# Attention one item deeper and bias tables moved into the first block of a hybrid decoder step

## The chip, the cores and the metric

The kernel runs on one core of one Trainium2 chip. The metric is the device time of one launch in microseconds (us), the median over several runs. Five engines work side by side: TensorE (PE, matrix products), VectorE (DVE), ScalarE (ACT), GpSimd (POOL) and SyncE (SP). Here POOL and SP only issue transfers: POOL those of the weights, SP all others.

## The reference

One inference step of a decoder with 2 layers, width 1024. It has 256 prompt tokens and 8 sequences that decode 8 tokens each, so 320 tokens in all, in float32. One layer is, cut to what matters:

```
x  = LN(a*x + 0.5*swiglu(x, ffn1))                  # 1024 -> 2816 -> 1024
q,k,v,g = split(x @ w_in)                           # three mixers share one projection
ya = rms(retention(qa, ka, va, state)) * silu(ga)
yb = dilated window attention, 4 heads, bias table  # decode: 8 x (up to 1024 cached keys, 768 kept)
yc = rms(softmax1(...) - lambda*softmax2(...)) @ v  # differential, 4 heads; decode: 8 x 1024 paged keys
x  = LN(a*x + [ya,yb,yc] @ w_out)
x  = LN(a*x + cross_attention(x, 256 memory tokens) @ w_xo)   # 4 heads of 256
x  = LN(a*x + 0.5*swiglu(x, ffn2))
```

Softmax is exp(s - max) divided by its sum. The bias of a score is a table value picked by the distance of query and key; the table is the same in both layers.

## The kernel before

All products with weights are taken as three products of rounded and remainder parts (`three`, L549 to L551). Weights come through `ring`, four places of 1 MB, filled by POOL; `w_used` says when a place is free. In the FFN, ACT rounds a weight chunk to `w_high` (L993), DVE makes `w_low` (L1245), PE multiplies. A chunk (`ffn_in`, 22 of them) is 48 matmuls of 320 columns.

**Setup.** SP loads the bias inputs, then `x`, then small inputs. PE multiplies the bias table with a one-hot matrix (L525), DVE adds a mask to make `brow`, SP writes `brow` to HBM and reads it back shifted as `hank`, `hank_d`, `hank_w`. POOL's first weight load waits for the write of `brow`. PE turns the shifted rows into tables (L530, L535 to L543) and DVE copies these out (L1215 to L1223). Only then does DVE go on to `low_x` (L1260) and `low_weights` (L1245), and PE to its first FFN chunk. The inputs of all this lie in `hid`, which that chunk's results will fill.

**Attention** is a list of items. `MIXER` has 16: `diff_dec` 0, `win_pro` 0, `win_pro` 1, `diff_dec` 1, `win_pro` 2, `diff_dec` 2, `win_pro` 3, `diff_dec` 3, and then `diff_pro` and `win_dec` by turns, 0 to 3. `CROSS` has 8: `cross_dec` and `cross_pro` by turns. A `_dec` item takes two of the eight decode sequences, a `_pro` item one head of the prompt. The steps of an item are: `scores` (PE), `maxima` (DVE adds the bias and takes the largest), `exponentials` (ACT, with the sums), `normalise` (DVE divides), `transposes` (PE, in up to three batches, each copied to `pT` by ACT's `copies`), `values` (PE), `outputs` or `own_heads` (DVE). Each engine has its own order written out; PE's is

```
scores(first, first)
for i in range(first, end):
    if i + 1 < end:
        scores(i + 1, first)
    transposes(i, first)
    if i > first and ITEMS[i - 1][0] == "cross_dec":
        own_heads(i - 1, first)
    values(i, first)
```

**Keys and values of decode items** come from HBM by SP, 4 MB for a `diff_dec` (16 pages), 3 MB for a `win_dec`, 4 MB for a `cross_dec`. Item n of a kind lies in `cache` if n is even and in `ring` if it is odd. There is no third place, so each load waits until `values` of the decode item two before it has read the place: `diff_dec` n waits for `diff_dec` n-2, `win_dec` 0 and 1 for `diff_dec` 2 and 3, `win_dec` n for n-2, `cross_dec` 0 for `win_dec` 2, `cross_dec` 2 and 3 for `cross_dec` 0 and 1. In `diff_pair`, `win_pair` and `cross_pair` this is one line each:

```
sp.wait_ge(o_psum.sem, o_psum.upto(l, after("diff_dec", g - 2)))
sp.wait_ge(o_psum.sem, o_psum.upto(l, after(*(("diff_dec", g + 2) if g < 2 else ("win_dec", g - 2)))))
sp.wait_ge(xv_psum.sem, xv_psum.upto(l, g - 1))
```

`scores` of a decode item begins with `entries_in`, PE's wait for that load. The lines of the trace are: `scores` L723 (`diff_dec`), L732 (`win_dec`), L748 (`cross_dec`), L753 (`cross_pro`); `transposes` L518; `values` L806 (both `_dec` kinds of the mixer), L825 (`cross_dec`), L833 (`cross_pro`); `own_heads` L844; loads L407 (pages), L412 (whole entries).

Of the kernel before, what the change touches and what calls it, by code (L numbers as in the profile page):

```python
# [78 lines left out]
NB = sum(BATCHES)  # L79

# [23 lines left out]
def build(nc, a, o):  # L104
    ctx = ExitStack()
    with ctx:
# [30 lines left out]
        sb("high_pad", [P, 64])  # L137
        bias_pro = sb("bias_pro", [P, NH, 256])
# [3 lines left out]
        bias_wn = sb("bias_wn", [P, 4, NS])  # L142
        decay = sb("decay", [P, HX, 256])
        decay_s = sb("decay_s", [NS, HX, NS])
        qdec = sb("qdec", [P, HX, 4, NS])
# [16 lines left out]
        stat = sb("stat", [P, 2, 16])  # L162
        small = sb("small", [P, 64])
# [58 lines left out]
        onehot = hflat[0:NBUCKET, 0:NU]  # L222
        counts = hflat[0:NH, 1288:1288 + NU]
        brow = hflat[0:NH, 2576:2576 + NU]
        hank_d = hflat[0:32, 3864:3864 + 1032]
        hank_w = hflat[0:32, 4896:4896 + 1032]
        rel = hflat[0:NBUCKET, 5928:5936]
        selJ = hflat[:, 5936:6064]
        sel_d = hflat[0:32, 6064:6192]
        sel_w = hflat[0:32, 6192:6320]  # L230
        mask_d = hflat[:, 6832:6864].rearrange("p (g b) -> p g b", g=4)
        mask_w = hflat[:, 6864:6896].rearrange("p (g b) -> p g b", g=4)
        lamv = hflat[:, 6320:6320 + 256].rearrange("p (l v d) -> p l v d", l=L, v=4)
        lamt = hflat[:, 6576:6576 + 128]
        lconst = hflat[:, 6704:6704 + 8]
# [49 lines left out]
        p_done = signal("p_done", NI)  # L285
# [71 lines left out]
        def wait_apart(eng, name, awaited, value):  # L357
# [10 lines left out]
        CONSTS = [(decay[:], "decay"), (decay_s[:], "decay_s"), (qdec[:], "qdec"),  # L368
                  (kmask[:], "kmask"), (kdec[:], "kdec"), (cos[:], "cos"), (sin[:], "sin"),
# [6 lines left out]
        def _(sp):  # L376
            for dst, name in BIAS:
                sp.dma_start(dst, a[name]).then_inc(bias_in, 16)
            sp.dma_start(xT[:], a["x"]).then_inc(x_in, 16)
# [9 lines left out]
            for dst, h0 in ((hank_d, HX), (hank_w, 0)):  # L389
                src = bass.AP(a["brow"].tensor, h0 * NU, [[NU, HX], [1, DT], [1, 1032]])  # L390
                sp.dma_start(dst, src).then_inc(hank_in, 16)
            for dst, name in CONSTS:
                sp.dma_start(dst, a[name]).then_inc(const_in, 16)
            sp.wait_ge(const_in, 16 * len(CONSTS))
# [88 lines left out]
        def _(pool):  # L483
            pool.wait_ge(brow_out, 16)
# [29 lines left out]
        def _(pe):  # L514
# [8 lines left out]
            for i in range(3):  # L523
                w = min(512, NU - 512 * i)
                last = mm(ps[0:NH, i, 0:w], rel, onehot[:, 512 * i:512 * i + w], start=True, stop=True)  # L525
            last.then_inc(set_pe, 1)
            pe.wait_ge(small_in, 16 * (len(SMALL) + 2))
            pe.wait_ge(hank_in, 16 * 3)
            for h in range(NH):
                last = mm(ps[:, 3 + h // 2, 256 * (h % 2):256 * (h % 2) + 256], selJ, hank[:, h, :],  # L530
                          start=True, stop=True)
            last.then_inc(set_pe, 1)


            mm(ps[:, 0, :], sel_d, hank_d[:, 0:512], start=True, stop=True)  # L535
            mm(ps[:, 1, :], sel_d, hank_d[:, 512:1024], start=True, stop=True)
            mm(ps[:, 2, 0:DT], sel_d, hank_d[:, 1024:1032], start=True, stop=True).then_inc(set_pe, 1)
            pe.wait_ge(set_dve, 4)

            mm(ps[:, 0, 0:256], sel_w, hank_w[:, 0:512].rearrange("p (a c) -> p a c", c=16)[:, :, 0:8],  # L540
# [1267 lines left out]
```

## Time and profile before

| | |
|---|---|
| median of 3 runs | 2061.14 us (2060.66 to 2064.3) |
| the profiled execution | 2063.47 us, its span 2061.8 us |
| PE busy | 1820.7 us (88% of the span) |
| DVE, ACT, POOL busy | 942.4, 667.1, 114.7 us |
| mean granted TensorE clock | 0.911 of full |
| mixer attention, layer 0 | 392.3 to 507.5 us of the span, PE busy 80.1 of the 116 us from 392 to 508 |
| cross attention, layer 0 | 687 to 745 us |
| FFN of layer 0, 51 to 100 us | 337 matmuls of PE, so 7.0 us for a chunk of 48; DVE busy 23.6 of the 49 us |

The span is that of the recorded instructions; the execution's own time is 1.7 us longer. Starts in the rows below are microseconds from the span's start. PE is busy nearly all the time in the FFNs and the projections; the idle time sits in the setup, in the two attentions of each layer and in the norms.

### The profile page before, as it was taken

Reading aid. Unit: us, or ns where it says so; the run is one execution under the profiler, and the core shown is the slowest. Engines: PE = TensorE matmul, PEld = TensorE weight load, DVE = VectorE, ACT = ScalarE, POOL = GpSimd, SP = SyncE. Lnnn points to the kernel's source line nnn. Section 1 sums busy time; section 2 is a strip of 40 time slices with the busy share of each in tenths; the row PEclk is TensorE's granted clock in tenths of the full one; section 3 lists DMA queues with packets and bytes.
Section 4 is the critical chain, followed back from the end, with each engine's and each line's share of the span. In section 5 each row is a group of like instructions: output and inputs, shape, how many; then the busy total and the mean of one; then the engine's idle time right before and its main releaser. Section 6 shows DMA issues by size and latency. Waiting matters only on the chain.

```text
span 2061.8 us, 29810 instructions
## 1 busy us (share of the span) xinstructions
PE 1820.7 (88%) x12246; PEld 1637.2 (79%) x12246; DVE 942.4 (46%) x1506; ACT 667.1 (32%) x911; POOL 114.7 (6%) x220
## 2 busy tenths in 40 slices
PE   3999999877898877999979999997788896799997
PEld 2999988644786667999969999884467774699997
DVE  3455353434454345554355543543436443545534
ACT  1333233223233223432234322422322341334323
POOL 0000100000000000000100001000000000000010
PEclk8999999877798998999989999997778988899998
DMA  5443453467244632443424434535653436234432
GB/s 182 143 142 131 143 204 136 156 243 285 85 143 141 245 143 82 145 160 114 161 94 142 158 117 156 202 123 200 264 203 117 149 140 245 82 123 142 143 128 82
DMA packets 61836, 319.33 MB, mean 155 GB/s; under 512 B 7866, under 2 KB 10298, under 8 KB 36650
## 3 DMA queue, kind: packets, MB, share of 16 engines
q0 software_dynamic: 31104, 205.53, 29.1%
q1 hardware_dynamic: 30634, 112.40, 14.7%
q8 instruction: 73, 1.20, 0.2%
q14 instruction: 25, 0.20, 0.0%
HBM read 307.12 MB, written 10.79 MB: 154 GB/s over the span
## 4 chain that ended last, share of the span: by engine, by line
PE 82%; DVE 9%; ACT 3%; DMA 3%; issue 2%; SPq 0%; ACTq 0%; DVEq 0%; POOLq 0%
PE ps L549 20%; PE ps L551 19%; PE ps L550 19%; PE ps L518 6%; PE ps L643 3%; PE ps L645 3%; PE ps L644 3%; PE ps L806 3%; DMA ring<-in_ckv 1%; DVE bn L1287 1%; PE ps L723 1%; DVE arena L1436 1%; PE ps L833 1%; DMA cache<-in_ckv 1%; DVE w_low L1245 1%
## 5 line engine op out<-in xcount | busy, mean ns | idle before, releaser
L549 PE MATMUL ps<-x_high,w_high 128*128 128x320 f32 x1408 | 439.6, 312 | 20.0 <-DVE w_low L1245 13.0
L550 PE MATMUL ps<-x_low,w_high 128*128 128x320 f32 x1408 | 438.6, 312 | 0.0
L551 PE MATMUL ps<-x_high,w_low 128*128 128x320 f32 x1408 | 438.5, 311 | 0.0
L993 ACT ACTIVATE w_high<-ring 128x2048 fp32r<-128x2048 f32 (+1 forms) x152 | 256.7, 1691 | 492.5 <-PE ps L551 479.2
L1245 DVE TENSOR_TENSOR w_low<-ring,w_high 128x2048 fp32r<-128x2048 f32 (+1 forms) x152 | 305.5, 2011 | 160.9 <-ACT w_high L993 160.7
L549 PEld LDWEIGHTS ps<-x_high,w_high 128*128 128x128 f32 x1408 | 267.8, 190 | 20.6 <-issue 13.9
L550 PEld LDWEIGHTS ps<-x_low,w_high 128*128 128x128 f32 x1408 | 267.7, 190 | 0.0
L551 PEld LDWEIGHTS ps<-x_high,w_low 128*128 128x128 f32 x1408 | 267.5, 190 | 0.0
L1252 DVE TENSOR_TENSOR m_low<-ring,m_high 128x1024 fp32r<-128x1024 f32 x112 | 137.0, 1224 | 193.9 <-ACT m_high L1036 193.9
L549 PE MATMUL ps<-h_high,w_high 128*128 128x320 f32 x704 | 220.0, 312 | 6.2 <-DVE h_low L1273 6.2
L490 POOL DMA_DIRECT2D ring<-in_w x216 | 114.5, 530 | 1909.0 <-PE ps L551 1304.3
L551 PE MATMUL ps<-h_high,w_low 128*128 128x320 f32 x704 | 217.6, 309 | 0.0
L550 PE MATMUL ps<-h_low,w_high 128*128 128x320 f32 x704 | 217.4, 309 | 0.0
L1036 ACT ACTIVATE m_high<-ring 128x1024 fp32r<-128x1024 f32 x112 | 118.3, 1059 | 295.2 <-PE ps L551 164.9
L1269 DVE TENSOR_TENSOR gate<-gate,ps 128x320 f32<-128x320 f32 x88 | 42.9, 488 | 274.3 <-PE ps L551 274.3
L549 PEld LDWEIGHTS ps<-h_high,w_high 128*128 128x128 f32 x704 | 132.2, 188 | 7.2 <-DVE h_low L1273 7.2
L550 PEld LDWEIGHTS ps<-h_low,w_high 128*128 128x128 f32 x704 | 132.2, 188 | 0.0
L551 PEld LDWEIGHTS ps<-h_high,w_low 128*128 128x128 f32 x704 | 132.1, 188 | 0.0
L549 PE MATMUL ps<-x_high,m_high 128*128 128x320 f32 x384 | 125.8, 328 | 4.0 <-DVE x_low L1576 4.0
L550 PE MATMUL ps<-x_low,m_high 128*128 128x320 f32 x384 | 123.5, 322 | 0.0
L551 PE MATMUL ps<-x_high,m_low 128*128 128x320 f32 x384 | 123.4, 321 | 0.0
L518 PE MATMUL ps<-ident,tok 128*128 128x128 f32 (+1 forms) x228 | 68.0, 408 | 48.8 <-ACT tok L1050 31.4
(270 smaller groups left out, 2530.0 us busy)
## 6 DMA issues: line engine op xcount, KB each, us to landing
ring<-in_w POOLq DMA_DIRECT2D x152, 1024.0 KB, 5.1
ring<-in_w POOLq DMA_DIRECT2D x64, 704.0 KB, 4.3
cache<-in_dkv SPq DMA_DIRECT2D x64, 256.0 KB, 5.7
ring<-in_dkv SPq DMA_DIRECT2D x64, 256.0 KB, 4.3
cache<-in_ckv SPq DMA_DIRECT2D x8, 2048.0 KB, 10.2
ring<-in_ckv SPq DMA_DIRECT2D x8, 2048.0 KB, 7.8
cache<-in_wkv SPq DMA_DIRECT2D x8, 1536.0 KB, 7.8
ring<-in_wkv SPq DMA_DIRECT2D x8, 1536.0 KB, 7.9
```

Of the source, the lines that this page charges most:

```text
L490: pool.dma_start(ring[:, r, 0:n], a[name][bass.ds(l * (a[name].shape[0] // L) + idx, 1)].rearrange("a p c -> (a p) c")).then_inc(w_ready[r ...
L518: return nc.tensor.transpose(out, in_, ident[0:in_.shape[0], 0:in_.shape[0]])
L549: mm(out, wh, xh, start=first, stop=False)
L550: mm(out, wh, xl, start=False, stop=False)
L551: return mm(out, wl, xh, start=False, stop=last)
L643: mm(out, xh, wh[:, c], start=first, stop=False)
L644: mm(out, xh, wl[:, c], start=False, stop=False)
L645: last = mm(out, xl, wh[:, c], start=False, stop=end)
L993: fn(w_high[:, pos % 2, 0:n], ring[:, pos % RING, 0:n], ACT.Copy).then_inc(hi_w.sem, 1)
L1036: fn(m_high[place][:, q % 2, :], ring[:, pos % RING, 1024 * (q % 2):1024 * (q % 2) + 1024], ACT.Copy)\
L1245: V.tensor_tensor(w_low[:, pos % 2, 0:n], ring[:, pos % RING, 0:n], w_high[:, pos % 2, 0:n].bitcast(F32), ALU.subtract).then_inc(lo_w.sem, 1)
L1252: V.tensor_tensor(m_low[place][:, q % 2, :], ring[:, pos % RING, 1024 * (q % 2):1024 * (q % 2) + 1024], m_high[place][:, q % 2, :].bitcast ...
```

## The change

The change does three things.

In attention every engine works one item further ahead. PE issues `scores(i + 2)` and `transposes(i + 1)` ahead of `values(i)`. The PSUM banks of scores go by kind (0 to 2 decode, 3 and 4 prompt), and transposes alternate between banks 5 and 6. The wait for `tm_dve` moves behind the first two `scores`.

For decode items `normalise` only takes the reciprocal of the sum, into one of four columns `weights`; the probabilities stay undivided, `transposes` waits for the exponentials alone, and the division is a second factor in the mask product of `outputs` and `own_heads`.

In the setup, POOL no longer waits for `brow`, `x` is loaded first, and the bias work moves: the rows behind the first `low_weights`, the tables into the FFN of layer 0 around chunk 20 of 22. Their inputs lie in other tensors now, among them the places of `decay`, `decay_s` and `qdec`, which SP loads (`LATE`) once the tables are made.

The head of the file, and SyncE's queue:

```diff
+DECODE = [k[-3:] == "dec" for k, _ in ITEMS]
+PROMPTS = [DECODE[:i + 1].count(False) for i in range(NI)]
+SCORES_AT = [0 if d else 3 for d in DECODE]
```

```diff
         def _(sp):
+            sp.dma_start(xT[:], a["x"]).then_inc(x_in, 16)
             for dst, name in BIAS:
                 sp.dma_start(dst, a[name]).then_inc(bias_in, 16)
-            sp.dma_start(xT[:], a["x"]).then_inc(x_in, 16)
...
             for dst, name in CONSTS:
                 sp.dma_start(dst, a[name]).then_inc(const_in, 16)
-            sp.wait_ge(const_in, 16 * len(CONSTS))
+            sp.wait_ge(set_pe, 3)
+            sp.wait_ge(set_dve, 4)
+            for dst, name in LATE:
+                sp.dma_start(dst, a[name]).then_inc(const_in, 16)
+            sp.wait_ge(const_in, 16 * len(CONSTS + LATE))
```

GpSimd's queue:

```diff
         @block.gpsimd
         def _(pool):
-            pool.wait_ge(brow_out, 16)
             for l in range(L):
```

TensorE:

```diff
+            def prompt_bias():
+                pe.wait_ge(small_in, 16 * (len(SMALL) + 2))
+                pe.wait_ge(hank_in, 16 * 7)
+                for h in range(NH):
+                    last = mm(ps[:, 4 + h // 2, 256 * (h % 2):256 * (h % 2) + 256], selJ, hank[:, h, :],
+                              start=True, stop=True)
+                last.then_inc(set_pe, 1)
+            def decode_bias():
+                pe.wait_ge(set_dve, 3)
+                mm(ps[:, 4, :], sel_d, hank_d[:, 0:512], start=True, stop=True)
+                mm(ps[:, 5, :], sel_d, hank_d[:, 512:1024], start=True, stop=True)
+                mm(ps[:, 6, 0:DT], sel_d, hank_d[:, 1024:1032], start=True, stop=True)
+                mm(ps[:, 6, 256:512], sel_w, hank_w[:, 0:256],
+                   start=True, stop=True)
+                mm(ps[:, 7, :], sel_w, hank_w[:, 256:768], start=True, stop=True)
+                mm(ps[:, 6, DT:2 * DT], sel_w, hank_w[:, 768:776], start=True, stop=True).then_inc(set_pe, 1)
...
                     for j in range(whole, NF):
+                        if l == 0 and u == 0 and j == whole:
+                            prompt_bias()
                         chunk(j, 0)
+                        if l == 0 and u == 0 and j == whole:
+                            decode_bias()
                     pe.wait_ge(gate_done.sem, gate_done.upto(l, NF * (u + 1)))
...
                 def scores(i, first):
                     kind, n = ITEMS[i]
-                    b0 = 3 * (i % 2)
-                    if i - 2 >= first:
+                    b0 = SCORES_AT[i]
+                    before = [j for j in range(first, i) if DECODE[j] == DECODE[i]]
+                    if before:
                         s = m_done if kind[:5] != "cross" else e_done
-                        pe.wait_ge(s.sem, s.upto(l, i - 1))
+                        pe.wait_ge(s.sem, s.upto(l, before[-1] + 1))
...
                 def transposes(i, first):
                     kind, n = ITEMS[i]
                     p = prob[i % 2]
-                    wait_apart(pe, "pe", p_done.sem, p_done.upto(l, i + 1))
+                    if DECODE[i]:
+                        pe.wait_ge(e_done.sem, e_done.upto(l, i + 1))
+                    else:
+                        pe.wait_ge(p_done.sem, p_done.upto(l, PROMPTS[i]))
                     for b in range(BATCHES[i]):
-                        if i > first or b:
-                            wait_apart(pe, "pe", t_done.sem, t_done.upto(l, BEFORE[i] + b))
+                        turn = BEFORE[i] + b
+                        if turn >= BEFORE[first] + 2:
+                            pe.wait_ge(t_done.sem, t_done.upto(l, turn - 1))
+                        bank = 5 + turn % 2
...
-                def attention(first, end):
+                def attention(first, end, before_transposes=None):
                     scores(first, first)
+                    scores(first + 1, first)
+                    if before_transposes:
+                        before_transposes()
+                    transposes(first, first)
                     for i in range(first, end):
-                        if i + 1 < end:
-                            scores(i + 1, first)
-                        transposes(i, first)
+                        if i + 2 < end:
+                            scores(i + 2, first)
                         if i > first and ITEMS[i - 1][0] == "cross_dec":
                             own_heads(i - 1, first)
+                        if i + 1 < end:
+                            transposes(i + 1, first)
                         values(i, first)
...
-                pe.wait_ge(tm_dve.sem, tm_dve.upto(l, 9))
                 pe.wait_ge(q_built.sem, q_built.upto(l, 1))
-                attention(0, len(MIXER))
+                def rows_out():
+                    pe.wait_ge(tm_dve.sem, tm_dve.upto(l, 9))
+                attention(0, len(MIXER), rows_out)
```

ScalarE:

```diff
-            act.wait_ge(set_dve, 2)
-            fn(small[:, 4:8], small[:, 0:4], ACT.Exp).then_inc(set_act, 1)
...
                 def attention(first, end):
                     exponentials(first)
+                    exponentials(first + 1)
                     for i in range(first, end):
                         copies(i)
-                        if i + 1 < end:
-                            exponentials(i + 1)
+                        if i + 2 < end:
+                            exponentials(i + 2)
```

VectorE:

```diff
+            def bias_rows():
+                dve.wait_ge(bias_in, 16 * len(BIAS))
+                dve.wait_ge(set_pe, 1)
+                V.tensor_tensor(brow, banks(4, 0, NH, NU), counts, ALU.add).then_inc(set_dve, 1)
...
+            def decode_bias():
+                dve.wait_ge(set_pe, 3)
+                V.tensor_copy(bias_dd[:], banks(4, 0, P, PAST))
+                V.tensor_tensor(view(bias_dn[:, 0, 0:1], [[DT, 32], [1, DT]]), view(ps[:, 6, 0:1], [[0, 32], [1, DT]]),
+                                view(mask_d[:, 0, 0:1], [[1, 32], [0, DT]]), ALU.add)
+                V.tensor_copy(bias_wd[:], banks(6, 0, P, 1024)[:, 256:1024])
+                V.tensor_tensor(view(bias_wn[:, 0, 0:1], [[DT, 32], [1, DT]]), view(ps[:, 6, DT:DT + 1], [[0, 32], [1, DT]]),
+                                view(mask_w[:, 0, 0:1], [[1, 32], [0, DT]]), ALU.add).then_inc(set_dve, 1)
...
+                    if DECODE[i]:
+                        w = weights[:, turn(i):turn(i) + 1]
+                        link(V.reciprocal(w, st[:, 8:9]))
+                        if kind == "diff_dec":
+                            link(V.tensor_tensor(w, w, sign, ALU.mult))
+                        return
                     link(V.reciprocal(st[0:r1, 12:12 + k], st[0:r1, 8:8 + k]))
-                    if kind == "diff_dec":
...
                     if kind == "diff_dec":
-                        last = V.tensor_tensor(view(own_d[n], [[P, 2], [1, P]]), view(ps[:, 7, 0:1], [[0, 2], [1, P]]),
-                                               view(heads_d, [[P, 2], [1, P]]), ALU.mult)
+                        last = V.scalar_tensor_tensor(view(own_d[n], [[P, 2], [1, P]]), view(ps[:, 7, 0:1], [[0, 2], [1, P]]),
+                                                      weight, view(heads_d, [[P, 2], [1, P]]), ALU.mult, ALU.mult)
...
                 def attention(first, end):
                     maxima(first)
+                    maxima(first + 1)
                     normalise(first)
                     for i in range(first, end):
                         if i + 1 < end:
-                            maxima(i + 1)
-                        elif end == NI:
+                            normalise(i + 1)
+                        if i + 2 < end:
+                            maxima(i + 2)
+                        elif i + 1 == end and end == NI:
                             low_half(H_XO)
                             low_half(H_XO + 1)
                         if i > first and ITEMS[i - 1][0] == "cross_dec":
...
                             own_heads(i)
                         else:
                             outputs(i)
-                        if i + 1 < end:
-                            normalise(i + 1)
                 def retention():
...
                 low_weights(0, 0)
+                if l == 0:
+                    bias_rows()
                 low_weights(0, 1)
+                if l == 0:
+                    lambdas()
                 dve.wait_ge(x_act.sem, x_act.upto(l, 0))
                 V.tensor_copy(cur[:], params[:, bass.ds(l, 1), :].rearrange("p a c -> p (a c)"))
                 V.tensor_copy(curg[:], subg[:, bass.ds(l, 1), :].rearrange("p a c -> p (a c)")).then_inc(cur_done.sem, 1)
                 wait_apart(dve, "dve", cur_done.sem, cur_done.upto(l, 1))
                 ffn_gate(0, POS_FFN1)
+                if l == 0:
+                    dve.wait_ge(const_in, 16 * len(CONSTS + LATE))
                 ready, after = ffn_out(0)
                 norm(0, 0.5, ready, None, after, lambda: low_half(H_FM))
                 low_half(H_FM + 1)

```

`own_heads` changes as `outputs` does. `prompt_bias` of DVE is the copy to `bias_pro` as it was, `lambdas` the short chain that makes lambda, with ACT's `Exp` behind its second `high_weights`. `hank_w` is read back in five pieces instead of one. SP's list of loads is otherwise as it was, and so are the three waits of the key and value loads quoted above.

## Rows read from the trace of the kernel before

**Rows 1.** The page, its part on the chain that ended last, by engine.
```profile
PE 82%; DVE 9%; ACT 3%; DMA 3%; issue 2%; SPq 0%; ACTq 0%; DVEq 0%; POOLq 0%
```

**Rows 2.** Timeline of the setup: start, duration, engine, line, operation.
```profile
2.20 0.36 SPq L379 DMA_DIRECT2D xT<-in_x  x1
...
10.38 2.34 ACT L979 ACTIVATE x_high<-xT 128x2560 fp32r<-128x2560 f32 x1
...
13.56 2.54 POOL L490 DMA_DIRECT2D ring<-in_w  x4 [12.98 <-DMA bias_rows<-hid]
...
23.67 1.91 ACT L993 ACTIVATE w_high<-ring 128x2048 fp32r<-128x2048 f32 x1 [10.84 <-DMA ring<-in_w]
...
27.29 5.15 PE L530 MATMUL ps<-tok,hid 128*128 128x256 f32 x16 [18.22 <-DMA hid<-bias_rows]
...
40.14 3.02 DVE L1260 TENSOR_TENSOR x_low<-xT,x_high 128x640 fp32r<-128x640 f32 x4
43.08 4.48 DVE L1245 TENSOR_TENSOR w_low<-ring,w_high 128x2048 fp32r<-128x2048 f32 x2
...
45.42 0.64 PE L549 MATMUL ps<-x_high,w_high 128*128 128x320 f32 x1 [6.58 <-DVE w_low L1245]
```

**Rows 3.** Waits of PE from 392 to 508 us: total, times, longest.
```profile
PE ps L518 <- DVE arena L1436: 12.0, 9, 2.9
```

**Rows 4.** Timeline of DVE, just ahead of the mixer attention of layer 0.
```profile
392.31 1.88 DVE L1359 COPY hid<-ps 128x512 f32<-128x512 f32 x3 [3.70 <-PE ps L645]
```

**Rows 5.** Chain that ended last, mixer attention of layer 0: start, duration.
```profile
394.40 2.87 PE ps L723 x24
...
406.21 3.75 PE ps L806 x72
...
413.95 3.02 PE ps L723 x24
...
425.57 4.19 PE ps L806 x72
429.77 2.01 PE ps L723 x24
...
440.77 3.49 PE ps L806 x72
...
468.27 3.01 PE ps L806 x56
...
504.13 3.41 PE ps L806 x56
```

**Rows 6.** Timeline of SyncE's queue, two of its load groups.
```profile
410.13 8.50 SPq L407 DMA_DIRECT2D cache<-in_dkv  x16
...
444.33 1.16 SPq L412 DMA_DIRECT2D cache<-in_wkv  x2
```

**Rows 7.** Windows: stretch, busy us of each engine, clock, DMA share, GB/s.
```profile
423.00:424.00 1.00, 1.00 (x4) 0.64 (x4) 0.00 (x0) 0.00 (x0) 0.00 (x0) 0.50 0.13 47
...
453.00:454.00 1.00, 0.81 (x4) 0.41 (x2) 0.00 (x0) 0.15 (x1) 0.00 (x0) 0.50 0.21 86
...
743.00:744.00 1.00, 0.41 (x1) 0.00 (x0) 0.56 (x1) 0.00 (x0) 0.00 (x0) 0.68 0.00 0
```

**Rows 8.** Chain that ended last, cross attention of layer 0.
```profile
694.82 1.93 PE ps L748 x32
698.95 1.98 PE ps L833 x8
...
704.02 1.97 PE ps L825 x16
706.37 12.26 DMA ring<-in_ckv
...
727.95 1.97 PE ps L825 x16
```

**Rows 9.** Timeline of PE, the last `values` of that attention.
```profile
739.65 3.75 PE L833 MATMUL ps<-arena,hid 128*128 128x256 f32 x8 [6.54 <-DVE x_low L1473]
```

More of the change, by code:

```diff
@@ L162, in build @@
         stat = sb("stat", [P, 2, 16])
+        weights = sb("weights", [P, 4])
         small = sb("small", [P, 64])
@@ L220, in build @@
         qxT = fm[:, :, 0:256]
[L222 to L235, printed above, removed]
+        rows = nc.alloc_sbuf_tensor_at("bias_scratch", [P, 3 * NU + 8], F32, offset=bias_at)
+        onehot = rows[0:NBUCKET, 0:NU]
+        counts = rows[0:NH, NU:2 * NU]
+        brow = rows[0:NH, 2 * NU:3 * NU]
+        rel = rows[0:NBUCKET, 3 * NU:3 * NU + 8]
+        hanks = nc.alloc_sbuf_tensor_at("hank_scratch", [32, 1032], F32, offset=decay_at)
+        hank_d = hanks[:, :]
+        misc = nc.alloc_sbuf_tensor_at("set_scratch", [P, 840], F32, offset=qdec_at)
+        selJ = misc[:, 0:128]
+        sel_d, sel_w = misc[0:32, 128:256], misc[0:32, 576:704]
+        mask_d = misc[:, 256:288].rearrange("p (g b) -> p g b", g=4)
+        mask_w = misc[:, 288:320].rearrange("p (g b) -> p g b", g=4)
+        lamv = misc[:, 320:576].rearrange("p (l v d) -> p l v d", l=L, v=4)
+        lamt = misc[:, 712:840]
+        lconst = misc[:, 704:712]
+        hank_w = tflat[0:32, 2048:2824]
         hank = tflat[:, 0:2048].rearrange("p (h c) -> p h c", h=NH)
@@ L524, in _ @@
                 w = min(512, NU - 512 * i)
-                last = mm(ps[0:NH, i, 0:w], rel, onehot[:, 512 * i:512 * i + w], start=True, stop=True)
+                last = mm(ps[0:NH, 4 + i, 0:w], rel, onehot[:, 512 * i:512 * i + w], start=True, stop=True)
             last.then_inc(set_pe, 1)
[L527 to L540, printed above, removed]
-               start=True, stop=True)
-            mm(ps[:, 1, :], sel_w, hank_w[:, 512:1024], start=True, stop=True)
-            mm(ps[:, 2, 0:DT], sel_w, hank_w[:, 1024:1032], start=True, stop=True).then_inc(set_pe, 1)
-            pe.wait_ge(set_dve, 5)
+            def prompt_bias():
[14 more added lines that the diff above has]
+                mm(ps[:, 6, DT:2 * DT], sel_w, hank_w[:, 768:776], start=True, stop=True).then_inc(set_pe, 1)
             for l in range(L):
@@ L780, in transposes @@
                                 for kb in range(2):
[L781 removed]
+                                    last = tr(ps[:, bank, 256 * kb + P * qb:256 * kb + P * qb + P],
                                               p[:, 256 * qb + P * kb:256 * qb + P * kb + P])
@@ L784, in transposes @@
                             for c in range(3):
-                                last = tr(ps[:, 6, P * c:P * c + P], p[:, P * c:P * c + P])
+                                last = tr(ps[:, bank, P * c:P * c + P], p[:, P * c:P * c + P])
                         last.then_inc(t_psum.sem, 1)
@@ L996, in _ @@
                 high_weights(0, 1)
+                if l == 0:
+                    act.wait_ge(set_dve, 2)
+                    fn(small[:, 4:8], small[:, 0:4], ACT.Exp).then_inc(set_act, 1)
                 act.wait_ge(cur_done.sem, cur_done.upto(l, 1))
@@ L1281, in ffn_gate @@
                     for j in range(whole, NF):
+                        if l == 0 and u == 0 and j == whole:
+                            prompt_bias()
                         chunk(j, 0)
+                        if l == 0 and u == 0 and j == whole:
+                            decode_bias()
                 def statistics(half):
```

112 lines of the change are left out of this document (54 added, 58 removed).

## The prediction

> **What bounds the kernel now.** I read the page first: PE makes 82% of the chain that ended last [rows 1], so only time in which PE stands, or work put onto it, moves the end. Where it stands I took from the timeline of the setup and from the chain inside the attentions.
>
> In the setup PE's first FFN matmul starts at 45.42, and the row names `w_low` as what it waited for. Going back: `w_low` follows `x_low` at 40.14, which follows DVE's bias copies, which wait for L530 at 27.29. The weights, sent for only at 13.56, reach ACT at 23.67 [rows 2]. So the bias tables hold the first block back for some 20 us.
>
> In the mixer attention PE stands 12.0 us in 9 waits for DVE's division (L1436) [rows 3], 1.3 us each. The rest is waits of under a microsecond between a transpose and its copy.
>
> Then the question of what a deeper pipeline triggers. `diff_dec` 0 ends its `values` at 409.96 (406.21 + 3.75) [rows 5], and SP sends for `diff_dec` 2 at 410.13, taking 8.50 us to issue the 16 pages [rows 6]. Traffic is down to a share of 0.13 in the window from 423 on [rows 7], so the load is in at 423.1: 13.2 us after `values`. Its `scores` start at 429.77 [rows 5], with 6.6 us to spare. A `win_dec` load is sent for at 444.33 [rows 6] and leaves a share of 0.21 in the window from 453 [rows 7]: in at 453.2, 8.9 us. In cross attention nothing is spare: the load on the chain from 706.37 runs 12.26 us [rows 8], which with its trigger I take as 12.7 us from `values`. These loads are not waited for, or hardly, because `values` of item n-1 comes ahead of `scores` of item n+1 (counting decode items). That is the order which the change turns round.
>
> **Part 1: setup.** `x` is sent for first, about 1.3 us earlier than its 2.20, and ACT, ready for it by its row at 10.38 less the 1.3 us of its table load, had it at 9.1 [rows 2], 6.9 us after issue. Alone it would now be in at 7.8; beside four weight loads that start at the same time I take 9.5, at worst 13. From there: table load 1.3, `x_high` 2.34, then on ACT `w_high` 1.91 while DVE does `x_low` in 3.02, then half of the 4.48 for two `w_low` [rows 2]: 9.5 + 3.6 + 3.0 + 2.2 = 18.3, with gaps 18.5. PE starts 26.9 us sooner (28.6 at best, 23.4 at worst). DVE's `brow` and the lambda chain come behind the first `w_low` and lie beside PE's first chunk.
>
> The bias products don't vanish, they move into PE's full stretch at chunk 20. L530 took 5.15 us for 16 records [rows 2], 0.32 each; at the rate of L833, 8 records of the same 256 columns in 1.98 [rows 8], they take 4.0. The window and differential tables are seven such widths, 14 records: 3.5 to 4.5. I take the faster rate, the FFN being at full clock: 7.5 us in all, 9.6 at the other. DVE's table copies lie beside PE: a chunk takes PE 7.0 us and DVE is busy for about half of it (the table of the profile before); if that cover were gone they would cost some 5 us. `LATE` is sent for in chunk 21 and is waited for by DVE ahead of `ffn_out`, while PE has the rest of that chunk and the first output block, over 10 us together; I cost it at nothing, and at a few microseconds if it is late. Setup: -26.9 + 7.5 = -19.4 us (-21.1 to -13.8).
>
> **Part 2: mixer attention.** PE no longer waits for the copies at 392.31 [rows 4], so `scores` start 2.1 us sooner than 394.40, and the first transposes miss the 1.3 us of division [rows 3]. First `values` end: 409.96 - 3.4 = 406.6.
>
> From there the loads set the time. `scores(i + 2)` of `diff_dec` 2 stands on PE ahead of `values` of `diff_dec` 1, and it waits for the load that `values` of `diff_dec` 0 released. Behind it are queued the transposes of the prompt item and those `values`, which release the next load. So each load starts only when the one before has landed and been computed on. One period is load + `scores` + prompt transposes + `values`. The items between are some 5 us of work inside the 13.2 or 8.9 us; PE stands the rest.
>
> `scores` take 2.01 us at full clock and 3.02 at half, `values` 3.49 to 4.19 (`diff_dec`) and 3.01 to 3.41 (`win_dec`) [rows 5]; prompt transposes 0.55 to 0.85 and `win_dec` scores 1.9 to 2.7, estimates by size. Three cases:
> - clock full: 13.2 + 2.0 + 0.55 + 3.5 = 19.25 twice, then 8.9 + 1.9 + 0.55 + 3.5 = 14.85, then 14.35 three times, then 5.5 for the last three steps: 406.6 + 101.9 = 508.5.
> - half throughout: 21.25 twice, 16.65, 15.85 three times, 6.0: 519.3.
> - half for `scores` and transposes, near full for `values`: 20.55 twice, 15.95, 15.45 three times, 5.9: 515.9.
>
> Before, the last `values` end at 507.54 (504.13 + 3.41) [rows 5]. The cases are +1.0, +11.8 and +8.4 us. After standing 6.54 us PE took 3.75 us for a group [rows 9] that takes 1.98 elsewhere [rows 8], half speed, and its clock came back, to a mean of 0.68, in the window from 743 [rows 7], four microseconds after it had begun. `scores` and transposes fill about that time, so I take the third case.
>
> The Trainium skill speaks against this change here: "TensorE: Matmul & The Clock Gate", section "HAM oscillation — how this bites in real kernels", says that a wait for a transfer between short bursts of matmuls sends the clock back to half, so that each burst starts slow. By it the time is that of the third case; without it, that of the first. Rows 9 agree for a wait of another cause.
>
> **Part 3: cross attention.** Now `scores` of `cross_dec` 1, at 694.82 [rows 8] as before (that load hangs on weights, not on attention), come ahead of `values` of `cross_dec` 0: 694.8 + 1.93 + 0.65 + 1.97 = 699.3. Then twice load + `scores` + transposes + `values`: at full clock 12.7 + 4.55 = 17.25, in the middle case 12.7 + 2.9 + 1.1 + 1.97 = 18.67, at half 19.6. Then `scores` and `values` of the prompt items, `own_heads`, two transposes and the last `cross_dec` values: 9.2 us (up to 11). The last `values` end at 743.0, 745.9 or 750.5 instead of 729.94 (727.95 + 1.97) [rows 8]: +13.1, +16.0 or +20.6. What follows, the `w_xo` load and the last prompt `values`, hangs on this point and shifts with it.
>
> **Part 4: division in the mask product.** It takes 0.8 us of DVE off each `diff_dec`, ahead of PE. Its gain is in part 2; once PE waits for loads it hides.
>
> **Sum.** Per layer 8.4 + 16.0 = 24.4, twice 48.8, less 19.4: +29.4 us. The profiled span of 2061.8 (own time 2063.47, 2.3 us over the median) becomes 2091.2, and the median 2061.14 becomes 2090.5.
>
> **The rivals.**
> - Clock stays up: same waits, no half speed. 2 x 14.1 - 19.4 = +8.8: 2070. For it: cross attention ran at full speed through its short waits [rows 8]. Against: rows 9, and the new waits are 5 to 8 us. With the best setup 2068.
> - Clock half for all of it: 2 x 32.4 - 19.4 = +45.4: 2106.5.
> - Loads land sooner (faster): in the new order each load runs alone, with PE mostly still. Eight loads per layer stand in the chain, sixteen in all, so it turns at 29.4 / 16 = 1.8 us less per load; at 3 us less it gives 2061.1 + 29.4 - 48 = 2042.5. Against: the `cross_dec` load moved 4.2 MB in its 12.26 us, and the 16 pages are 8.50 us of issue alone.
> - Loads are hidden anyway and the pipeline gives what its order promises: 2061 - 19.4 - 42 = 2000, if of the 36 us that PE stands in a mixer attention (116 less 80.1) some 15 are left. It would need `values` to release loads earlier than the code says.
>
> **How the numbers follow.** Middle case 0.52, clock up 0.18, clock half 0.15, loads sooner 0.09 and hidden 0.03, and 0.03 that the parts cancel within 0.2% (about what a measurement of this kernel tells from no change). Faster is 0.12, same 0.03, slower 0.85. Predicted 2090.5 us. The range goes from the clock-up case with the best setup, 2067, to the clock-half case, 2107; about 0.15 is outside.
>
> **What the profile should show.** PE's first FFN matmul at 17 to 22 us. PE waiting at L723, L732 and L748 for DMA into `cache` and `ring`, 5 to 8 us each, at six places in each mixer and two or three in each cross attention; now that is almost nothing. Granted clock 0.5 at the `scores` behind them. No wait of PE for L1436 at decode items. A load of `diff_dec` 3 sent for near 427, not 430, and that of `cross_dec` 3 near 717 on the old scale. The prediction is wrong if PE doesn't wait for DMA at these lines, or if the first block starts no sooner.

## The result, and the profile after

The changed kernel takes 2097.42 us (median of 4 runs, 2091.88 to 2101.18), the kernel before, on the same chip, 2062.72 (2060.66 to 2068.1). The ratio is 1.0162, with a 95% interval of 1.0131 to 1.0193: the change makes the kernel 34.7 us slower. The profiled execution has an own time of 2097.91 us and a span of 2096.2, against 2061.8 before: +34.4, where the forecast was +29.4.

First the page of the changed kernel, its part on the chain that ended last, by engine. It answers to [rows 1].

```profile
PE 79%; DMA 9%; DVE 7%; ACT 2%; SPq 1%; issue 1%; ACTq 0%; DVEq 0%; POOLq 0%
```

DMA rises from 3% to 9% of the chain and DVE falls from 9% to 7%. What PE waits for shows the same. These are rows of its list of waits, over the whole execution: who waits, for whom, total us, times, longest.

```profile
PE ps L754 <- DMA ring<-in_wkv: 30.6, 4, 7.8
PE ps L754 <- DMA cache<-in_wkv: 24.3, 4, 9.0
PE ps L770 <- DMA ring<-in_ckv: 22.5, 4, 7.3
PE ps L745 <- DMA ring<-in_dkv: 19.9, 2, 10.2
...
PE ps L770 <- DMA cache<-in_ckv: 14.4, 2, 7.3
...
PE ps L745 <- DMA cache<-in_dkv: 10.4, 2, 5.8
```

L745, L754 and L770 are the `scores` matmuls of the three decode kinds (L723, L732 and L748 before). They wait 122.1 us for loads, in 18 waits; before, the three lines waited some 5 us together. Further lines of the changed kernel: L533 `transposes` (L518), L833 `values` of the mixer's `_dec` items (L806; not the L833 of before), L852 `values` of `cross_dec` (L825), L860 `values` of `cross_pro` (L833), loads L423 and L428 (L407 and L412).

The setup, timeline of the changed kernel (start, duration, engine, line, operation), beside [rows 2]:

```profile
1.76 2.54 POOL L505 DMA_DIRECT2D ring<-in_w  x4 [1.18 <-PEq L535]
...
7.21 1.28 ACT L1013 ACT_TABLE_LOAD   x1 [7.21 <-DMA xT<-in_x]
...
16.24 0.64 PE L566 MATMUL ps<-x_high,w_high 128*128 128x320 f32 x1 [0.31 <-DVE w_low L1289]
...
158.97 3.61 PE L548 MATMUL ps<-tok,set_scratch 128*128 128x256 f32 x16
```

PE starts the first block at 16.24, not at 45.42: 29.2 us sooner. The table products that stood ahead of it now stand at 158.97, 16 records in 3.61 us.

The chain that ended last, in the mixer attention of layer 0 (start, duration, engine, line, instructions), beside [rows 5]:

```profile
380.55 3.06 PE ps L833 x72
...
391.98 6.67 DMA cache<-in_dkv
398.79 3.85 PE ps L745 x24
403.12 2.28 PE ps L833 x72
...
413.94 5.97 DMA ring<-in_dkv
420.06 3.51 PE ps L745 x24
424.04 2.28 PE ps L833 x72
426.72 10.08 DMA cache<-in_wkv
436.94 3.00 PE ps L754 x24
```

What is new is an alternation that the kernel before did not have: load, `scores`, `values`, next load. Each load begins only after the `values` that free its place, and each `values` stands behind `scores` that wait for the load before. In [rows 5] there is no DMA row at all. SyncE's queue shows the triggers; it answers to [rows 6]:

```profile
383.78 8.55 SPq L423 DMA_DIRECT2D cache<-in_dkv  x16
...
405.56 8.84 SPq L423 DMA_DIRECT2D ring<-in_dkv  x16
...
426.34 0.81 SPq L428 DMA_DIRECT2D cache<-in_wkv  x2
```

They lie at most 0.2 us behind the ends of `values` at 383.61, 405.40 and 426.32. In windows around the first of these waits (stretch; busy us of PE, PEld, DVE, ACT, POOL; granted clock; DMA share; GB/s), and over the whole mixer attention, beside [rows 7]:

```profile
397.00:398.00 1.00, 0.00 (x0) 0.00 (x0) 0.00 (x0) 0.00 (x0) 0.00 (x0) 0.50 0.16 61
398.00:399.00 1.00, 0.21 (x4) 0.23 (x8) 0.00 (x0) 0.00 (x0) 0.00 (x0) 0.50 0.01 4
403.00:404.00 1.00, 1.00 (x38) 0.95 (x40) 1.00 (x1) 0.00 (x0) 0.00 (x0) 1.00 0.00 0
371.57:496.36 124.79, 70.00 (x881) 42.36 (x880) 38.71 (x162) 32.21 (x96) 0.00 (x0) 0.74 0.58 214
```

The same stretch of the kernel before, from the first `scores` to the last `values`:

```profile
394.40:507.54 113.14, 79.90 (x880) 48.74 (x880) 41.32 (x167) 33.91 (x96) 0.00 (x0) 0.73 0.70 262
```

The clock is at half (1.2 GHz) when the load lands and full (2.4 GHz) again at 403. So `scores` behind the load take 3.85 us, and the `values` behind them 2.28. The same `scores` take 2.01 at full clock. Over the whole mixer attention the clock is no lower than before (0.74 and 0.73), and the same matmuls keep PE busy for 9.9 us less. What grew is the time in which PE stands, from 33.2 to 54.8 us.

Cross attention of layer 0, the same chain, beside [rows 8]:

```profile
682.88 1.90 PE ps L852 x16
685.17 12.31 DMA cache<-in_ckv
697.61 3.64 PE ps L770 x32
701.25 1.05 PE ps L533 x4
702.30 2.25 PE ps L852 x16
704.94 12.21 DMA ring<-in_ckv
717.28 3.27 PE ps L770 x32
```

Two loads of over 12 us stand in it one after the other, where [rows 8] have one. Here, unlike in the mixer, the clock is lower too: from the first `scores` to the last prompt `values` it is 0.80 where it was 0.91, with PE busy 44.9 us of 75.6 (before, 39.5 of 55.7).

Cut at landmarks that both traces have, the 34.4 us are (in ordinary figures, not a view):

| stretch | before | after | difference |
|---|---|---|---|
| start to norm transposes behind FFN1 | 290.03 | 269.01 | -21.0 |
| to the last mixer `values`, layer 0 | 217.5 | 227.4 | +9.9 |
| to the y transposes (retention, w_out) | 41.6 | 37.3 | -4.3 |
| to the last prompt `values` of cross attention | 194.3 | 213.2 | +18.9 |
| FFN2 of layer 0, FFN1 of layer 1 | 553.4 | 553.6 | +0.3 |
| layer 1: mixer; retention; cross | | | +11.5; -1.4; +20.6 |
| rest | | | -0.1 |

### The profile page after: what moved, and what is told of

Its sections match the earlier page's. It is cut to its first block, busy times and chain, and to the rows that moved or that the text cites. A ratio compares the mean times of both kernels' runs of the same rounds, so it can differ in the third digit from the quotient of the medians.

```text
span 2096.2 us, 29729 instructions
## 1 busy us (share of the span) xinstructions
PE 1807.5 (86%) x12246; PEld 1623.0 (77%) x12246; DVE 930.4 (44%) x1481; ACT 663.0 (32%) x911; POOL 114.3 (5%) x220
## 4 chain that ended last, share of the span: by engine, by line
PE 79%; DMA 9%; DVE 7%; ACT 2%; SPq 1%; issue 1%; ACTq 0%; DVEq 0%; POOLq 0%
PE ps L566 19%; PE ps L568 19%; PE ps L567 19%; PE ps L533 5%; PE ps L664 3%; PE ps L665 3%; PE ps L666 3%; DMA ring<-in_ckv 2%; DMA cache<-in_wkv 2%; DMA ring<-in_wkv 2%; PE ps L833 2%; SPq L423 1%; DMA cache<-in_ckv 1%; PE ps L754 1%; PE ps L770 1%
## 5 line engine op out<-in xcount | busy, mean ns | idle before, releaser
L566 PEld LDWEIGHTS ps<-x_high,w_high 128*128 128x128 f32 x1408 | 268.2, 191 | 15.2 <-issue 13.9
L568 PE MATMUL ps<-h_high,w_low 128*128 128x320 f32 x704 | 217.5, 309 | 0.0
L533 PE MATMUL ps<-ident,tok 128*128 128x128 f32 (+1 forms) x228 | 69.7, 416 | 48.5 <-ACT tok L1084 31.7
## 6 DMA issues: line engine op xcount, KB each, us to landing
cache<-in_ckv SPq DMA_DIRECT2D x8, 2048.0 KB, 10.6
```

The source lines that it names most:

```text
L533: return nc.tensor.transpose(out, in_, ident[0:in_.shape[0], 0:in_.shape[0]])
L566: mm(out, wh, xh, start=first, stop=False)
L568: return mm(out, wl, xh, start=False, stop=last)
```

## The experiments

Ten kernels were run, each timed beside the kernel before. My theory was that the loads, put one behind the other by the new order on PE, cost what the deeper pipeline and the new setup give. The rivals were that the clock is the whole of it, that the PSUM banks or the undivided sums cost something themselves, and that loads would be as much in the way of the kernel before.

**The two parts alone.** `e1_setup_only` is the kernel before with only the hunks that touch SyncE, GpSimd's first wait, the scratch places, `prompt_bias`, `decode_bias` and the Exp of lambda:

```
+            sp.dma_start(xT[:], a["x"]).then_inc(x_in, 16)
             for dst, name in BIAS:
...
-            pool.wait_ge(brow_out, 16)
...
+                        if l == 0 and u == 0 and j == whole:
+                            prompt_bias()
```

> Only the setup part of the change; attention as before. The loads theory (attention's loss is key and value loads sent for too late, and the setup is a plain gain that adds to it) expects the 21 us by which the changed kernel reached the end of the first FFN sooner, undiminished at the end: 2041 us, 0.990 of before. A rival, that the two parts disturb each other (the setup's late loads or its clock reach into attention), expects under 10 us of gain or more than 30.

`e2_attention_only` has all the other hunks:

```
-                    b0 = 3 * (i % 2)
+                    b0 = SCORES_AT[i]
...
-                        if i + 1 < end:
-                            scores(i + 1, first)
+                        if i + 2 < end:
+                            scores(i + 2, first)
```

> Only the attention part of the change; setup as before. Loads theory: the rest of the sum, 34 + 21 = +55 us, 2117 us, 1.027 of before, with PE waiting at its decode scores for loads some 60 us per layer. If the parts disturb each other, this and the setup alone don't add up to the whole.

Measured: 2039.11 us for the setup alone (ratio 0.9891, 0.9866 to 0.9916) and 2121.95 for the attention alone (1.0299, 1.0274 to 1.0324). The kernel before took 2061.31 beside them. Both lie near what was expected (2041 and 2117). That is -22.2 and +60.6 us, together +38.4, near the +34.7 of the whole. The change is a gain and a larger loss, and the two hardly touch.

**Are loads in the way?** `e5_after_half_loads` is the changed kernel, `e6_before_half_loads` the one before, both with half the bytes in each decode load that waits for a place:

```
+                        w = 512 if g < 2 else 256
+                        sp.dma_start(entry(g, b2, 512 * pg, w), src[:, 0:w]).then_inc(kv_ready[2 * (g % 2) + b2].sem, 16)
...
-                    sp.dma_start(entry(g, b2, 0, n), src).then_inc(kv_ready[2 * (g % 2) + b2].sem, 16)
+                    sp.dma_start(entry(g, b2, 0, n // 2), src[:, 0:n // 2]).then_inc(kv_ready[2 * (g % 2) + b2].sem, 16)
```

> The changed kernel, but the key and value loads that follow an earlier item's values move half the bytes: diff_dec 2 and 3, all win_dec and all cross_dec load only the first half of each entry (the keys); their values are what lay in the place before, so the output isn't the reference's. Loads theory: in the changed order each such load stands in PE's chain, so its time falls by some 2 us (diff_dec, where issuing 16 pages takes 8.5 us by itself), 4 us (win_dec) and 5 us (cross_dec) at 16 or so places: 40 to 65 us less than the changed kernel, 2035 to 2055 us. Rival (the deeper order costs by itself): less than 15 us gained, since the order is untouched.

> The kernel before with the same halved loads (the same part of the computation left out). Loads theory: its order sends for a load early enough, so almost nothing moves: 0 to 5 us less than before, 2056 to 2062 us. A rival that traffic as such slows PE, in any order, expects a gain here as large as in the changed kernel.

Measured: 2019.46 us (0.9783, 0.9766 to 0.98) and 2060.07 (0.9989, 0.9979 to 1.0). The same cut is worth 78 us after and about 2 before. So the loads bind in the new order and did not in the old one. The 78 are more than the 40 to 65 that I had given: PE's waits for these loads fall from 122.1 to 48.4 us, by 4.1 at each of 18 places, where I had counted some 16. From the chain of `e5_after_half_loads`:

```profile
392.67 2.60 DMA cache<-in_dkv
395.40 3.86 PE ps L746 x24
...
432.93 5.75 DMA ring<-in_wkv
438.81 3.00 PE ps L755 x24
```

The waits are shorter and still there, and `scores` behind the page load are still at half clock. SyncE still takes 8.65 us to issue its 16 pages (from 384.34), so from the trigger to `scores` it is 11.1 us and not 15.0.

**What the clock costs.** `e7_busy_waits` is the changed kernel with matmuls of no use ahead of each decode wait, into the bank that `scores` will overwrite:

```
+                    for _ in range({("diff_dec", 2): 5, ("diff_dec", 3): 8, ("win_dec", 0): 3, ("win_dec", 1): 6, ("win_dec", 2): 7,
+                                    ("win_dec", 3): 6, ("cross_dec", 1): 3, ("cross_dec", 2): 6, ("cross_dec", 3): 6}.get((kind, n), 0)):
+                        mm(ps[:, b0, :], ident[:], bias_dd[:, 0:512], start=True, stop=True)
```

> The changed kernel with 3 to 8 matmuls of 512 columns put ahead of each of the waits for a load, into the bank that the scores will overwrite; they add nothing to the result. They fill most of the time in which PE stands. Clock theory: the scores behind the wait then run at the full clock, 2.0 instead of 3.85 us and alike, 1.5 us at 17 places: 15 to 30 us less than the changed kernel, 2068 to 2083 us, with the loads as long as before. Rival (the half speed behind a wait costs nothing at the end, or the waits are all of the loss): 2095 us or more.

Measured: 2072.86 us (1.005, 1.0032 to 1.0067), 24.6 less than the changed kernel, as the clock theory expected, though PE has more to do. In its chain the `scores` (L748 there) are at full speed. Its window shows the clock at 0.90 over the mixer attention, not 0.74.

```profile
393.89 6.26 PE ps L739 x10
400.15 1.97 PE ps L748 x24
402.60 2.28 PE ps L836 x72
```

```profile
371.50:490.00 118.50, 96.44 (x950) 54.88 (x942) 39.08 (x165) 32.55 (x97) 0.53 (x1) 0.90 0.62 230
```

So the half clock behind the waits costs the changed kernel some 25 us, and the standing more: with the clock kept up the kernel is still slower than before, though it has the setup's gain of 22. The 25 are not simply a part of the difference of 60.6 to the kernel before, whose mixer attention had a mean clock of 0.73 as well.

**Moving the wait behind `values`.** `e3_values_first` keeps the changed kernel's depth for prompt items, and issues the `scores` of a decode item behind the `values` of the item two before it. These are the `values` of the decode item before, which free the place of the next load; in the changed kernel they came behind the wait:

```
-                        if i + 2 < end:
+                        if i + 2 < end and not DECODE[i + 2]:
                             scores(i + 2, first)
...
                         values(i, first)
+                        if i + 2 < end and DECODE[i + 2]:
+                            scores(i + 2, first)
```

> The changed kernel with one move: TensorE issues the scores of a decode item behind the values of the item two before it, instead of ahead of them; prompt scores stay two ahead, and so do all transposes. Loads theory: each load is again sent for without waiting for the load before it, so PE's waits for loads fall from some 120 us in all to under 30, and the time to 2030 to 2042 us. Rival (the deeper order costs by itself, through its copies, its bank turns or a lower clock): most of the loss stays, 2080 to 2095 us.

Measured: 2060.69 us (0.9994, 0.9981 to 1.0006). I had expected 2030 to 2042, so this missed. The load waits are gone from PE's list, as expected. What I had not seen is what takes their place, by its list of waits:

```profile
PE ps L533 <- ACT arena L1118: 35.1, 16, 2.7
...
PE ps L533 <- DVE arena L1496: 27.3, 8, 4.0
PE ps L533 <- DVE arena L1492: 26.7, 14, 3.1
```

L1118 is an exponential, L1492 and L1496 are divisions. In this order only the `scores` of the next prompt item stand on PE, in the mixer, between a decode item's `scores` and its transposes, so PE waits for maxima, exponentials and, for prompt items, division. These three rows are 89 us, where the changed kernel has some 12. One wait went and another came: only 37 us of the changed kernel's loss are recovered. The result lies between the two forecasts, so it doesn't refute the rival that the deeper order costs something by itself: with no wait for these loads left, this kernel is still 74 us slower than the next one.

**One item ahead, with the rest of the change.** `e4_one_ahead` returns PE, ACT and DVE to the order of the kernel before, and keeps banks by kind, two banks for transposes, undivided sums and the new setup:

```
                     for i in range(first, end):
-                        if i + 2 < end:
-                            scores(i + 2, first)
+                        if i + 1 < end:
+                            scores(i + 1, first)
+                        transposes(i, first)
                         if i > first and ITEMS[i - 1][0] == "cross_dec":
                             own_heads(i - 1, first)
-                        if i + 1 < end:
-                            transposes(i + 1, first)
                         values(i, first)
```

> The changed kernel with attention one item ahead as before, on all engines; undivided decode sums, banks by kind, two transpose banks and the new setup stay. Loads theory: 2025 to 2040 us, below the setup alone, because the transposes of decode items no longer wait for the division (1.3 us each) nor for the copy of the batch before (0.8 us), though only where a load does not end last. Rival (those two edits are worth nothing because every place is bound by its load): 2041 us, as the setup alone.

Measured: 1986.43 us (0.9632, 0.9605 to 0.9659), 111 us under the changed kernel and 39 under what I gave it at best. It is the fastest full version of the study. Its chain and one window:

```profile
393.99 2.35 PE ps L833 x72
...
405.92 5.75 DMA ring<-in_dkv
411.81 3.77 PE ps L745 x24
...
420.70 2.35 PE ps L833 x72
```

```profile
370.99:460.72 89.73, 65.91 (x881) 40.29 (x880) 38.59 (x162) 33.59 (x96) 0.00 (x0) 0.90 0.86 323
```

The mixer attention of layer 0 takes 89.7 us, against 113.1 before and 124.8 after, and the DMA share in it is 0.86: loads and matmuls run beside each other. It has the same 881 matmul records as the changed kernel; the clock is 0.90.

**Where that gain is.** Against `e1_setup_only`, `e4_one_ahead` has two main things more, and each was taken away alone. (It also has the score banks by kind and the later wait for the rows, `tm_dve`; neither was run alone.) `e8_one_bank` puts the transposes back in one bank:

```
-                        if turn >= BEFORE[first] + 2:
-                            pe.wait_ge(t_done.sem, t_done.upto(l, turn - 1))
-                        bank = 5 + turn % 2
+                        if turn >= BEFORE[first] + 1:
+                            pe.wait_ge(t_done.sem, t_done.upto(l, turn))
+                        bank = 6
```

> The one-ahead kernel (1986 us), but the transposes all use bank 6 and wait for the copy of the batch before, as in the kernel before. If the second bank carries the gain over the setup alone (2039 us), this gives it back: 16 waits of 0.8 us per mixer attention, and with them the clock falls to half again, 2015 to 2035 us. If the undivided decode sums carry it: 1986 to 2000 us.

`e9_divide_first` divides decode sums ahead of the transposes, as before, in two banks:

```
-                    if DECODE[i]:
-                        pe.wait_ge(e_done.sem, e_done.upto(l, i + 1))
-                    else:
-                        pe.wait_ge(p_done.sem, p_done.upto(l, PROMPTS[i]))
+                    pe.wait_ge(p_done.sem, p_done.upto(l, i + 1))
```

> The one-ahead kernel with its two transpose banks, but the decode items divided before their transposes, as in the kernel before. With one bank and undivided sums the time was 2019 us, with both edits 1986, with neither 2039. If the two edits add, this gives 2039 - 33 = 2006 us. If they only pay together, through a clock that stays up, 2015 us or more.

Measured: 2018.88 us (0.9789, 0.9771 to 0.9807) and 2002.86 (0.9696, 0.9676 to 0.9716). Starting from the 2039.1 of the setup alone, the undivided sums give 20.2, the two banks 36.2, both 52.7. Both single figures hold the later wait for the rows, which takes away 2.2 us of standing ahead of the first `scores` of each layer, and the score banks. With the 4.4 us counted once they make 20.2 + 36.2 - 4.4 = 52.0, so within the noise (about 4 us for each of these medians) the two edits add, as was expected of `e9_divide_first` (2006 us). The 2018.88 lie in the range given for the case that the second bank carries a gain, though the undivided sums carry one too. How the second bank gives so much is seen in the mixer attention of layer 0, worked out from the windows:

| kernel | length, us | PE busy | PE idle | clock |
|---|---|---|---|---|
| before | 113.1 | 79.9 | 33.2 | 0.73 |
| changed | 124.8 | 70.0 | 54.8 | 0.74 |
| `e3_values_first` | 117.5 | 74.4 | 43.1 | 0.74 |
| setup only | 114.0 | 80.8 | 33.2 | 0.74 |
| one bank, undivided | 101.1 | 73.9 | 27.2 | 0.82 |
| two banks, divided | 101.6 | 75.4 | 26.2 | 0.78 |
| two banks, undivided | 89.7 | 65.9 | 23.8 | 0.90 |

In `e8_one_bank` the wait that the second bank takes away is small, by its list:

```profile
PE ps L533 <- ACT arena L1124: 11.0, 16, 0.7
...
PE ps L533 <- ACT arena L1128: 5.5, 8, 0.7
```

These are the copies of the `diff_dec` and the `win_dec` items, 16.5 us in 24 waits over both layers; with two banks 2.0 us are left.

Going on to two banks there takes 3.4 us of idle time from this attention and 8.0 of busy time. The larger part comes as matmuls that run faster, with the clock at 0.90 and not 0.82. The bank is the only edit between the two kernels, so the clock's rise follows from it; by which of the waits it does so is not shown.

**Do loads bind there too?** `e10_one_ahead_half_loads` is `e4_one_ahead` with the loads of `e5_after_half_loads`:

```
+                    sp.dma_start(entry(g, b2, 0, n // 2), src[:, 0:n // 2]).then_inc(kv_ready[2 * (g % 2) + b2].sem, 16)
```

> The one-ahead kernel with the halved loads of the earlier run (the same part of the computation left out). It has some 26 us of waits for loads left in all. If these are now what bounds it, 1960 to 1972 us; if PE's other waits take their place, 1975 to 1985 us.

Measured: 1964.82 us (0.9514, 0.9498 to 0.953), 21.6 less, and in the range given for the case that loads bound it. PE's waits for loads in `e4_one_ahead` come to 26 us over the whole execution. So once the rest is mended, loads are worth 22 us in the good order, against 78 in the changed one. With halved loads on both sides the deeper order is still 55 us slower (2019.46 against 1964.82), with 48 us of waits for loads left in it. The runs don't say how much of the 111 us the loads would take if they cost nothing at all.

## Why the prediction held, point by point

**Setup** was -26.9 + 7.5 = -19.4; measured -29.2 + 8.2 = -21.0, and -22.2 for the setup alone. `x` was in at 7.2 and not 9.5: 6.3 us after its issue, where it had taken 6.9 with no weight loads beside it, so there is no sign that they slowed it. Of the 8.2 us, the bias products take 3.3 (from 158.97) and 3.5 (from 169.54). The last 1.4 are about what a short fall of the clock costs right behind them, with PE busy throughout:

```profile
174.00:177.00 3.00, 3.00 (x13) 3.00 (x12) 1.94 (x4) 0.00 (x0) 0.00 (x0) 0.50 0.02 1
```

Of the nine kernels with this setup, only this one and `e8_one_bank` show it in their profile, so that part is chance. The late tables were not waited for.

**First `values`** of the mixer were to end 3.4 us sooner in relation to the start of the layer's attention; they end at 383.61, which is 5.4 sooner (409.96 - 21.0 - 383.61 = 5.35).

**The chain of loads** in the mixer was the step on which it hung, and it is there as written: six waits in each mixer and three in each cross attention, 18 in all, at the lines named. In layer 0 they are 3.4 to 10.2 us long, where I had said 5 to 8. The terms were off in ways that partly cancel:

| term, us | predicted | measured, layer 0 |
|---|---|---|
| `diff_dec`, end of `values` to `scores` | 13.2 | 15.2, 14.7 |
| `win_dec`, the same | 8.9 | 10.6, 9.9, 11.3, 10.0 |
| `cross_dec`, the same | 12.7 | 12.8, 12.7 |
| `scores` of `diff_dec` behind a wait | 3.0 | 3.85, 3.51 |
| `scores` of `win_dec` behind a wait | 2.7 | 3.00 |
| `scores` of `cross_dec` behind a wait | 2.9 | 3.64, 3.27 |
| `values` of `diff_dec` | 3.5 | 2.28 |
| `values` of `win_dec` | 3.0 | 1.9 to 2.6 |

The loads were mis-sized for one reason. I took a load as in when its traffic had ceased, and the windows show 0.16 of traffic in 397 to 398 while the chain's row of this load ends at 398.65 (391.98 + 6.67). A load was in some 1.5 us later than the fall of its traffic said. In quarters of a microsecond a rest of the traffic (shares of 0.04 to 0.28) goes on to 398.25, so PE goes on about half a microsecond behind the last of it, and what I had missed is mainly this tail. The `cross_dec` figure came from a row of the chain [rows 8], which has this in it, and was right to 0.1 us. The 3.02 us that I took from [rows 5] for `scores` at half clock held a change of clock; wholly at half they take 3.85. Behind the waits they ran wholly or mostly at half, and the `values` at full or nearly, since the clock came back about as they began. Per layer, the mixer cost +9.9 and +11.5 where I had +8.4.

**Cross attention** was +16.0 and came to +18.9 and +20.6. Besides `scores` at half clock, `cross_dec` 1 waited for its own load for 3.4 us in layer 0 and ran at half clock (3.36 us). I had its start unchanged, hanging on weights.

**The half clock**, the difference between my third and first cases, was 2 x 7.4 + 2 x 2.9 = 20.6 us. `e7_busy_waits` puts it at 24.6, with 33 us of waits for loads left. The Trainium skill, "TensorE: Matmul & The Clock Gate", section "HAM oscillation — how this bites in real kernels", says that bursts between waits for transfers start slow. By that rule the trace agrees: 3.85 us against 2.01 for the same 24 `scores` matmuls. The rule alone would not have given the loss: the larger part is standing, not slowness.

**The division** was to hide behind the loads once PE waits for them. `e2_attention_only` and `e3_values_first` do not isolate it in the changed order, so that stays argued. In the one-ahead order it is worth 16.4 us (2002.86 to 1986.43), or 20.2 with one bank, which holds the later wait for the rows too. PE's waits for the division (L1481 and L1486) fall from 25.8 to 4.0 us with it.

**Not foreseen:** the stretch of retention and `w_out` behind the mixer is 4.3 us shorter in layer 0 and 1.4 in layer 1. In layer 0 its clock is 0.80 where it was 0.66, and PE is busy 29.5 us in it, not 35.0; its first eight transposes take 1.09 us, not 1.97.

**In sum** the forecast lacked +5.0 of the +34.4 us: -1.6 in the setup, +4.6 in the mixers, +7.5 in cross attention, -5.7 in retention and +0.2 elsewhere. The mechanism and the path were right. That the total came within 7 us of the measured 2097.42 owes something to luck: the attentions cost 12.1 us more than forecast, and setup and retention gave 7.3 more. One sum of the prediction is off: its cross attention at half clock ends at 699.3 + 2 x 19.6 + 11 = 749.5 by its own terms, not 750.5, so the range should have ended at about 2105; nothing here depends on it.

## What to carry to other kernels

A deeper software pipeline over a fixed number of load places can put the wait for one load ahead of the instruction that frees the next load's place: list for each buffer which instruction frees it and which waits for it, and see that on the in-order engine the freeing one comes first. The same change held good parts (setup, second transpose bank, undivided sums, with the later wait for the rows 75 us together) and one bad (the order, 111 us by the difference to `e4_one_ahead`), so a change that moves the time little is worth taking apart. Where a wait is moved, look at what the engine meets next: `e3_values_first` gave back by waits for ACT and DVE most of what it took from DMA. The other way out, a third place for the loads, was not tried.

## What the runs showed that was not expected

- PE went on some 1.5 us after the bulk of a load's traffic had ended (a share of 0.81 in 396 to 397, 0.16 in 397 to 398, PE at 398.79), and half a microsecond after the last of it.
- A second PSUM bank for transposes takes away waits of at most 0.7 us each, 16.5 us in all on the list, and is worth 32 us (2018.88 to 1986.43). The granted clock in the mixer attention goes from 0.82 to 0.90 with it.
- A change can make the matmuls faster and the kernel slower: in the mixer attention of the changed kernel PE is busy for 9.9 us less than before and stands for 21.6 us more.
- Matmuls of no use ahead of a wait give back 24.6 us, in a kernel where PE is 86% busy.
- Halving the bytes of the 16 page loads leaves SyncE's issue as it was (8.55 and 8.65 us), and the time from trigger to `scores` goes only from 15.0 to 11.1 us, and from 14.5 to 10.6 for the next load.
